# Sixteen instead of fourteen slots in the weight ring, a router built from ranks among pairs, and a first expert item that begins on half of its tokens

## The diff under test

- The expert phase's ring has 16 slots; the units of the looped item use 14 of them. The room comes from `shared_at`: the expert phase's buffers now begin over the mixers' part of the constants, and small buffers that only the mixers use moved out of `small`. The last slot's first load waits for the last use of the mixer's norm parameters.
- The router counts for each expert how many experts lie ahead of it (all pairs at once); selected are those with fewer than two ahead. Ranks in the tables are stored plus one, so that zero means "none".
- The tables of items are rows of one array, filled by one product and one reduction. They are made in five parts, which stand between the splits of the first item's units 5 to 20.
- Units 1 and 2 of the first item are split by DVE after the gather matrix, unit 2 after the low parts of the gathered tokens. The scaled residual is written by ACT instead of DVE.
- The first item's gather goes to PSUM banks 4 and 5, and PE waits for the first half of the tokens' columns ahead of unit 0 and for the second half ahead of unit 2. Fewer transposes that only keep PE busy: 14 and 8 instead of 30 and 20.

```diff
-SLOTS_A, SLOTS = 7, 14
+SLOTS_A, SLOTS = 7, 16
+
+LOOP_SLOTS = 14
...
+    if g >= LOOP_BASE:
+
+        g = LOOP_BASE - SLOTS + (g - LOOP_BASE) % LOOP_SLOTS
...
+        cat = place("cat", [P, TILES, D])
+        small = place("small", [P, 64])
+        cst_at = cursor[0]
         cst = place("cst", [P, N_CONST])
-        cat = place("cat", [P, TILES, D])
-        small = place("small", [P, 2048])
-        shared_at = cursor[0]
+
+        shared_at = (cst_at + COLS["mfox"][0] * 4 + 31) // 32 * 32
+        small_mix = place("small_mix", [P, SMALL_MIX])
...
+                    if slot == SLOTS - 1:
+
+                        sp.wait_ge(s_lnd, 2 * DEPTH)
...
-                    hold(sp, s_used, j * ITEM_UNITS + (LOOP_BASE + k - SLOTS + 1))
+                    hold(sp, s_used, j * ITEM_UNITS + (LOOP_BASE + k - LOOP_SLOTS + 1))
...
             copy_tokens(0, True)
+            nc.scalar.activation(cat[:], h[:], ACT.Copy, scale=ALPHA).then_inc(s_res, 1)
...
                     norm(3, h, ln_gb, (s_gb, 48), adds, router_copy)
-                    split(nb + U_OUT + 5)
...
-                splits(3, 6)
+                splits(3, 5)
+                if lists:
+                    lists[0]()
+                splits(6, 6)
                 gate_silu(0)
                 if before is not None:
                     add_item(before.n, column(item_cw, before))
-                splits(7, 10)
+                splits(7, 8)
+                if lists:
+                    lists[1]()
+                splits(9, 10)
                 hidden(0)
-                splits(11, 14)
+                splits(11, 11)
+                if lists:
+                    lists[2]()
+                splits(12, 14)
                 hidden_lo(0)
                 dve.wait_ge(s_sT, it.n + 1)
                 gather_matrix(column(item_rk, it, 1), it.x_big())
...
                     nc.vector.memset(ps[0:64, 5, :], 0.0).then_inc(s_zr, 1)
                 splits(15, 15)
                 gate_silu(1)
-                splits(16, 18)
+                splits(16, 16)
+                if lists:
+                    lists[3]()
+                splits(17, 18)
                 hidden(1)
-                splits(19, 22)
+                splits(19, 19)
+                if lists:
+                    lists[4]()
+                splits(20, 22)
...
-            nc.vector.memset(item_rk, -1.0)
-            nc.vector.memset(ftab, 0.0)
-            link(nc.vector.memset(item_cw, 0.0))
+            nc.vector.memset(tab, 0.0)
+            nc.vector.tensor_copy(vals[:, 4, :], c("iota8"))
...
-            link(nc.vector.tensor_tensor(lg, ps[:, 0:TILES, 0:N_EXP], b_rt.unsqueeze(1).to_broadcast(e16), ALU.add))
-
-            def first_largest(logits, largest, onehot):
-                link(nc.vector.tensor_reduce(largest.rearrange("p t e -> p (t e)"), logits, AX, ALU.max))
-                link(nc.vector.tensor_tensor(eq, logits, wide(largest), ALU.is_equal))
-                link(nc.vector.tensor_tensor(eq, eq, cols("first"), ALU.mult))
-                link(nc.vector.tensor_reduce(fi.rearrange("p t e -> p (t e)"), eq, AX, ALU.min))
-                link(nc.vector.tensor_tensor(onehot, cols("first"), wide(fi), ALU.is_equal))
-
-            first_largest(lg, m1, oh1)
-            link(nc.vector.scalar_tensor_tensor(lg2, oh1, -3e38, lg, ALU.mult, ALU.add))
-            first_largest(lg2, m2, oh2)
-            nc.vector.tensor_tensor(sel, oh1, oh2, ALU.add).then_inc(s_sel, 1)
-            nc.vector.tensor_tensor(dd, m2, m1, ALU.subtract).then_inc(s_rd, 1)
-            split(MOE_BASE + 2)
+            link(nc.vector.tensor_tensor(logits, ps[:, 0:TILES, 0:N_EXP], b_rt.unsqueeze(1).to_broadcast(e16), ALU.add))
+            other, own = logits.unsqueeze(2).to_broadcast(e288), logits.unsqueeze(3).to_broadcast(e288)
+            lower = c("lower").rearrange("p (a b) -> p a b", a=N_EXP).unsqueeze(1).to_broadcast(e288)
+            nc.vector.tensor_tensor(pair_gt, other, own, ALU.is_gt)
+            link(nc.vector.tensor_tensor(pair_eq, other, own, ALU.is_equal))
+            link(nc.vector.tensor_tensor(pair_eq, pair_eq, lower, ALU.mult))
+            link(nc.vector.tensor_tensor(pair_gt, pair_gt, pair_eq, ALU.add))
+            link(nc.vector.tensor_reduce(ahead, pair_gt, AX, ALU.add))
+            link(nc.vector.tensor_scalar(sel, ahead, 1.5, None, ALU.is_lt))
+            dve.sem_inc(s_sel, 1)
+
+            link(nc.vector.tensor_scalar(oh1, ahead, 0.0, None, ALU.is_equal))
+            link(nc.vector.tensor_tensor(oh2, sel, oh1, ALU.subtract))
+            link(nc.vector.tensor_tensor(ahead, oh2, oh1, ALU.subtract))
+            link(nc.vector.tensor_tensor(ahead, ahead, logits, ALU.mult))
+            nc.vector.tensor_reduce(dd.rearrange("p t e -> p (t e)"), ahead, AX, ALU.add).then_inc(s_rd, 1)
             dve.wait_ge(s_rk, 1)
             link(nc.vector.tensor_tensor(rkm, ps[:, 6, 0:TILES * N_EXP].rearrange("p (t e) -> p t e", t=TILES), sel, ALU.mult))
-            link(nc.vector.tensor_scalar(rkm, rkm, -1.0, None, ALU.add))
             gather_matrix(lambda t: rkm[:, t, 0:1], True)
             nc.vector.tensor_copy(cnt, ps[:, 7, 0:N_EXP])
-            nc.vector.tensor_scalar(cat[:], h[:], ALPHA, None, ALU.mult)
-            dve.wait_ge(s_re, 1)
-            link(nc.vector.tensor_scalar(w1, ee, 1.0, None, ALU.add))
-            link(nc.vector.reciprocal(w1, w1))
-            link(nc.vector.tensor_tensor(w2, w1, ee, ALU.mult))
-            link(nc.vector.tensor_tensor(cwe, oh1, wide(w1), ALU.mult))
-            link(nc.vector.tensor_tensor(eq, oh2, wide(w2), ALU.mult))
-            link(nc.vector.tensor_tensor(cwe, cwe, eq, ALU.add))
-
-
-            link(nc.vector.scalar_tensor_tensor(key, cnt, 8.0, c("tie"), ALU.mult, ALU.add))
-            link(nc.vector.tensor_tensor(pair, key.unsqueeze(1).to_broadcast(e88), key.unsqueeze(2).to_broadcast(e88), ALU.is_gt))
-            link(nc.vector.tensor_reduce(rank, pair, AX, ALU.add))
-            link(nc.vector.tensor_tensor(at_pos, rank.unsqueeze(1).to_broadcast(e88),
-                                         c("posrank").unsqueeze(2).to_broadcast(e88), ALU.is_equal))
-
+            split(MOE_BASE + 1)
             tokens_lo(0, None)
-
-            def pick(dst, values):
-                link(nc.vector.tensor_tensor(pair, at_pos, values.unsqueeze(1).to_broadcast(e88), ALU.mult))
-                link(nc.vector.tensor_reduce(dst, pair, AX, ALU.add))
-
-            for t in range(TILES):
-                pick(item_rk[:, t, 0:N_EXP], rkm[:, t, :])
-                pick(item_cw[:, t, 0:N_EXP], cwe[:, t, :])
-            pick(ftab[:, 0:N_EXP], c("iota8"))
-            pick(ov, cnt)
-
-            nc.vector.tensor_tensor(ov2[:, 0:N_EXP], ov, c("cap"), ALU.is_gt)
-            nc.vector.tensor_tensor(ov2[:, N_EXP:TWICE], ov, c("cap2"), ALU.is_gt)
-
-            for i, name in enumerate(("cap", "cap2")):
-                o = N_EXP * i
-                nc.vector.scalar_tensor_tensor(rkc[:, :, o:o + N_EXP], item_rk[:, :, 0:N_EXP], 1.0, cols(name), ALU.add, ALU.subtract)
-                nc.vector.tensor_copy(cwc[:, :, o:o + N_EXP], item_cw[:, :, 0:N_EXP])
-                ins = nc.vector.tensor_copy(fic[:, o:o + N_EXP], ftab[:, 0:N_EXP])
-            link(ins)
-            link(nc.vector.tensor_tensor_scan(inc, ov2, ov2, 0.0, ALU.add, ALU.max))
-            link(nc.vector.tensor_tensor(exc, inc, ov2, ALU.subtract))
-            o4 = [P, OVER, TWICE]
-            link(nc.vector.tensor_tensor(osel, exc.unsqueeze(1).to_broadcast(o4), c("overj").unsqueeze(2).to_broadcast(o4), ALU.is_equal))
-            link(nc.vector.tensor_tensor(osel, osel, ov2.unsqueeze(1).to_broadcast(o4), ALU.mult))
-
-            def pick_over(dst, values):
-                link(nc.vector.tensor_tensor(oprod, osel, values.unsqueeze(1).to_broadcast(o4), ALU.mult))
-                link(nc.vector.tensor_reduce(dst, oprod, AX, ALU.add))
-
-            for t in range(TILES):
-                pick_over(item_rk[:, t, N_EXP:POSITIONS], rkc[:, t, :])
-                pick_over(item_cw[:, t, N_EXP:POSITIONS], cwc[:, t, :])
-            pick_over(ftab[:, N_EXP:POSITIONS], fic)
-            link(nc.vector.tensor_scalar(item_rk[:, :, N_EXP:POSITIONS], item_rk[:, :, N_EXP:POSITIONS], -1.0, None, ALU.add))
-
-            link(nc.vector.tensor_scalar(ftab[:, 0:1], inc[:, TWICE - 1:TWICE], 1.0, None, ALU.add))
-            nc.vector.tensor_copy(itab[:, 0:POSITIONS + 1], ftab).then_inc(s_tab, 1)
-
-            item(Item(0), None, 3)
+            split(MOE_BASE + 2)
+
+            def weights():
+
+                dve.wait_ge(s_re, 1)
+                link(nc.vector.tensor_scalar(w1, ee, 1.0, None, ALU.add))
+                link(nc.vector.reciprocal(w1, w1))
+                link(nc.vector.tensor_tensor(w2, w1, ee, ALU.mult))
+                nc.vector.tensor_tensor(oh1, oh1, wide(w1), ALU.mult)
+                link(nc.vector.tensor_tensor(oh2, oh2, wide(w2), ALU.mult))
```

(35 more changed lines are left out.)

## The program it belongs to

```python
def moe_ffn(h, w_router, b_router, w_gate, w_up, w_down):
    hf = h.reshape(B * S, D)                                   # 256 x 1024
    logits = (hf @ w_router) + b_router                        # 256 x 8
    top_v, top_i = lax.top_k(logits, TOP_K)                    # 2 of 8
    top_w = jax.nn.softmax(top_v, axis=-1)
    combine = jnp.sum(jax.nn.one_hot(top_i, N_EXPERTS) * top_w[..., None], axis=1)
    out = jnp.zeros_like(hf)
    for e in range(N_EXPERTS):                                 # D_FF = 3584
        out = out + combine[:, e:e + 1] * swiglu(hf, w_gate[e], w_up[e], w_down[e])
    return out

def reference(...):
    h = layer_norm(x, ln_in_g, ln_in_b)
    for l in range(DEPTH):                                     # 2
        h = layer_norm(ALPHA * h + token_mixers(h, l, ...), ln_mix_g[l], ln_mix_b[l])
        y = moe_ffn(...) if l % 2 else swiglu(...)
        h = layer_norm(ALPHA * h + y, ln_ffn_g[l], ln_ffn_b[l])
    return h
```

## The kernel as it stood

| | before |
|---|---|
| median of 3 runs | 1654.53 us (1654.35 to 1659.11) |
| the profiled execution's own time | 1653.32 us |
| its span in the profile | 1651.5 us |
| mean granted TensorE clock | 0.973 |
| PE / PEld / DVE / ACT / POOL busy | 94% / 69% / 58% / 45% / 2% |
| HBM read | 471.50 MB, 286 GB/s over the span |

### Profiler output for the unedited kernel

The page is one execution under the profiler, slowest core; times in us unless marked ns, Lnnn a source line. Parts: engine busy times, 40 slices in busy tenths (PEclk is TensorE's granted clock), DMA queues, the critical chain, the costliest instruction groups (busy, mean ns, idle before and its releaser), DMA issues.

```text
span 1651.5 us, 18668 instructions
## 1 busy us (share of the span) xinstructions
PE 1557.0 (94%) x7600; PEld 1140.1 (69%) x7600; DVE 963.3 (58%) x904; ACT 738.5 (45%) x678; POOL 40.2 (2%) x30
## 2 busy tenths in 40 slices
PE   5999888999998999979899999999999999999996
PEld 3977777788886887867788436885368853688633
DVE  5547667455556546666899206993069930599403
ACT  3356654333433446653577105771057720477201
POOL 0000040000000000031000000000000000000000
PEclk9998989999999998989999999999999999999998
DMA  8353254455552452246699999999999999999994
GB/s 306 118 204 115 89 194 163 161 196 178 181 199 104 145 213 103 80 175 252 268 367 374 356 426 425 426 426 397 427 425 426 425 400 426 426 425 426 412 425 190
DMA packets 67013, 473.76 MB, mean 287 GB/s; under 512 B 8064, under 2 KB 8192, under 8 KB 10096
## 3 DMA queue, kind: packets, MB, share of 16 engines
q1 hardware_dynamic: 66096, 467.95, 70.9%
q0 software_dynamic: 832, 4.63, 0.8%
HBM read 471.50 MB, written 1.05 MB: 286 GB/s over the span
## 4 chain that ended last, share of the span: by engine, by line
PE 80%; DVE 9%; DMA 5%; ACT 3%; issue 2%; POOL 1%; SPq 0%; DVEq 0%; ACTq 0%; POOLq 0%
PE ps L1530 20%; PE ps L1531 19%; PE ps L1532 19%; PE ps L1873 11%; DMA raw_a<-in_w_item 4%; PE ps L1907 3%; DVE lo_a L987 2%; PE ps L1847 2%; PE ps L1836 1%; PE ps L1880 1%; ACT w_hi L662 1%; PE ps L1696 1%; PE ps L1560 1%; DMA raw_a<-in_w_mix 1%; DVE small L1003 1%
## 5 line engine op out<-in xcount | busy, mean ns | idle before, releaser
L987 DVE TENSOR_TENSOR lo_a<-raw_a,w_hi 128x2048 fp32r<-128x2048 f32 (+2 forms) x117 | 252.2, 2160 | 199.1 <-ACT w_hi L662 198.1
L662 ACT ACTIVATE w_hi<-raw_a 128x2048 fp32r<-128x2048 f32 (+2 forms) x117 | 209.5, 1796 | 180.0 <-PE ps L1532 174.5
L1530 PE MATMUL ps<-w_hi,act_hi 128*128 128x512 f32 (+1 forms) x640 | 254.8, 398 | 24.3 <-DVE act_lo L1053 11.4
L1531 PE MATMUL ps<-lo_a,act_hi 128*128 128x512 f32 (+1 forms) x640 | 249.8, 390 | 0.0
L1532 PE MATMUL ps<-w_hi,act_lo 128*128 128x512 f32 (+1 forms) x640 | 249.2, 389 | 0.0
L1328 DVE TENSOR_TENSOR lo_a<-raw_a,w_hi 128x2048 fp32r<-128x2048 f32 x81 | 184.3, 2289 | 19.7 <-ACT w_hi L898 18.8
L1530 PE MATMUL ps<-w_hi,x_hi 128*128 128x512 f32 x448 | 177.5, 396 | 9.0 <-DVE lo_a L1328 7.2
L898 ACT ACTIVATE w_hi<-raw_a 128x2048 fp32r<-128x2048 f32 x81 | 155.4, 1918 | 62.5 <-PE ps L1532 58.0
L1328 DVE TENSOR_TENSOR lo_b<-raw_b,w_hi 128x2048 fp32r<-128x2048 f32 x72 | 164.4, 2289 | 21.0 <-ACT w_hi L898 21.0
L1532 PE MATMUL ps<-w_hi,x_lo 128*128 128x512 f32 x448 | 174.6, 390 | 0.0
L898 ACT ACTIVATE w_hi<-raw_b 128x2048 fp32r<-128x2048 f32 x72 | 138.6, 1925 | 52.8 <-PE ps L1532 52.8
(11 more groups left out here) (254 smaller groups left out, 2228.9 us busy)
## 6 DMA issues: line engine op xcount, KB each, us to landing
raw_a<-in_w_item SPq DMA_DIRECT2D x210, 1024.0 KB, 11.4
raw_b<-in_w_item SPq DMA_DIRECT2D x144, 1024.0 KB, 14.7
raw_a<-in_w_mix SPq DMA_DIRECT2D x60, 1024.0 KB, 4.9
raw_w<-in_w_item SPq DMA_DIRECT2D x24, 1024.0 KB, 15.5
raw_a<-in_w_mix SPq DMA_DIRECT2D x8, 512.0 KB, 3.8
ln_gb<-in_ln_mix POOLq DMA_DIRECT2D x2, 1024.0 KB, 5.0
cst<-in_consts SPq DMA_DIRECT2D x1, 1178.0 KB, 20.1
h<-in_x SPq DMA_DIRECT2D x2, 512.0 KB, 8.0
```

The lines of the kernel that those rows point to most:

```text
L662: nc.scalar.activation(w_hi[:, HI_SLOT[g], 0:n], raw(slot)[:, 0:n], ACT.Copy).then_inc(s_hi, 1)
L987: nc.vector.tensor_tensor(w_lo(slot)[:, 0:n], raw(slot)[:, 0:n], w_hi[:, HI_SLOT[g], 0:n].bitcast(F32), ALU.subtract).then_inc(s_lo, 1)
L1530: nc.tensor.matmul(dst, xh, wh, start=start, stop=False)
L1531: nc.tensor.matmul(dst, xh, wl, start=False, stop=False)
```

## Timing with the edit

About level: a run takes 0.22% less time than it did.

The changed kernel takes 1649.26 us (median of 20 runs, 1646.87 to 1651.8), the kernel before 1652.18 us (20 runs, 1648.52 to 1659.11). The ratio is 0.9978, with a 95% interval of 0.9968 to 0.9987: faster by 0.2%, 3 to 4 us. Forecast were 1638 us and 16 us less.

A forecast was written before the change was run, and what follows sets the result against it. The weight stream was taken to bound the kernel from the end of the first item on. Router minus 7.5, ring minus 4.9 and dips minus 4 us sum to 16.4 us off 1654.5: 1638 us, range 1632 to 1648.

The forecast's parts named there:

- the weight stream sets the time: From the end of the first item on, the stream at 426 GB/s, 2.46 us per unit, was to set the time.
- two more units in the ring: End of the first item, ring full and stream standing still: 16 slots let two more units lie ahead, minus 4.9 us.
- dips in the stream: Later big items, ring briefly full (397 instead of 426 GB/s): two dips mostly vanish, the looped item's stays, minus 4 us.
- The router's terms: Router to first item: PE work starts about 7 us earlier; with the tables' gain and DVE's charge, minus 7.5 us.
- two DVE splits of 2.2 us each: Router: splits of 2.21 us ahead of the logits and 2.2 us ahead of the gather matrix leave the path.
- 3.1 us of transposes: Router: 16 fewer of the 30 warming transposes, 0.2 us each, save 3.1 us, partly hidden.
- the strongest way to be wrong: Half clock through gather and first units, table parts stalling splits, dips from the queue: about 1660 us; no own chance given.
- Tables: First item, unit 3: PE ran dry while DVE made tables for some 7.5 us; ending that returns 2 to 3 us.
- the parts between the splits: First item: the five table parts add about 7 us to a busy DVE; 2 us charged against the gain.

## Looking back

### Why the prediction was wrong

The prediction took 16.4 us off; 3 to 4 us came (1652.2 to 1649.3 us, ratio 0.9978, 0.9968 to 0.9987), 5.2 us between the two profiles.

- **The main cause: the bound was misnamed.** The prediction said that from the end of the first item on the weight stream sets the time, and took 4.9 us for two more units in the ring and 4 us for dips in the stream, 8.9 of 16.4 us. PE sets it. With the bytes of the stream halved, and the work of every engine kept, the kernel took 1649.42 us (1649.26 with all bytes), and each pair of a small and a big item 209.5 us, to about 0.1 us as before the halving. With a third of the big items' matmuls left out it took 1630.66 us. The stream needs 84 x 2.46 = 206.6 us for a pair, and a pair takes 209.5 us. The stream is a close second, and that is what misled: 426 GB/s and a DMA share of 1.00 look like the limit.
- **The rows before said so.** Two signs were read past. PE was busy 40.00 of 40 us also where the items are small; where the stream is the limit (the kernel with fewer matmuls) PE shows 33 to 34 of 40 in many stretches. And the stream halted at the end of big items (34 GB/s at 915 to 920, 397 GB/s over 1120 to 1160): it was waiting for PE to free slots. I took the halts for a loss of the stream's time that a deeper ring returns; a ring that fills up in every round says instead that its reader is the slower side. What a deeper ring can return is the time that PE waits for weights, and that was small: PE stood 1.74, 1.82 and 2.05 us at the start of the three later big items before, and 1.32 us at each after, with all bytes or half of them. That is 1.65 us in all, and the three pairs became 1.35 us shorter. With 14 slots put back alone they grew by 0.5 us together, and the waits were 1.32, 1.81 and 1.59 us.
- **The router's terms were too large, and the clock took most of the gain back.** Predicted: the first item starts 7 us earlier, by two DVE splits of 2.2 us each taken off its path and by 3.1 us of transposes that only keep PE busy. It started 1.8 us earlier. The granted clock was 0.50 (1.2 GHz) for 20.5 us, from 771 to 791 us, against 10.2 us in two parts before. PE had waited 1.4 to 1.5 us for the norm just ahead, in both kernels, but before the change 30 transposes in a row followed, and the clock came back at 778. With 30 and 20 transposes put back alone, the half clock lasted 3.4 us in the profile, and the first unit started 18.5 us after the first logits matmul, against 25.1 us before the change and 23.3 us with it: 6.6 us gained, and 4.8 us of them lost by dropping the transposes. That 6.6 is near the forecast 7 is luck. 3.3 us of it come from the clock: the same first logits and 30 transposes took 6.9 for 8.6 us, the gather 3.70 for 5.33 us. From the second logits to the gather it took 6.2 us for 8.0, so the two splits and the shorter router on DVE gave 1.85 us together, not 4.4; the first split had run beside the second logits (both from 780.6 or 780.8 to near 782.8 us). The last 1.5 us are PE's wait behind the gather, gone as the first item begins on half of its tokens, a term that the sum did not have.
- **The transposes were counted as 3.1 us of pure cost,** and the clock only as the strongest way to be wrong. That sentence named the right cause, but put it to a slower kernel, and gave it no share in the sum. The Trainium skill, TensorE: Matmul & The Clock Gate, Part 1, says that the throttled state is the default and activity releases it. The traces agree: behind 30 transposes the clock came back 6.8 us after it had fallen, behind 14 of them it stayed at half for 20.5 us.
- **Tables: the sign was right.** Predicted were 2 to 3 us back for no longer holding up unit 3, less 2 us for the parts between the splits. PE's wait at unit 3 had been 1.60 us; it is gone, and within the first item 1.5 us came. With the five parts put together ahead of unit 3 the first item took 4.7 us longer, and the kernel 1654.3 us, ratio to the kernel before 0.9993 (0.9978 to 1.0007): without this placement no gain clear of the noise would be left.
- **What stays open.** With 14 slots the waits at the big items were shorter than before the change (4.72 against 5.61 us in all); no run shows why. How much of the 4.8 us of the clock would be seen in the total is not settled either. The kernel with 30 and 20 transposes took 1649.03 us, the changed one 1649.26 us, in different runs; and in five of its ten runs the mean clock was as low as with 14 and 8 (0.969 or 0.970, against 0.972 or 0.973 in the others), so more transposes do not keep the clock every time.

### What to carry to other kernels

When two resources both look full, find out which one waits. A stream that halts for free slots once per round is waiting for its reader. Do not add up the halts of the stream, add up the waits of the reader: here the halts promised 8.9 us, the waits of PE held 1.65 us. Marks that recur (here the gathers, 209.9 us apart) compared with the bytes between them (206.6 us) give the margin in one division. Look at what runs beside a step before counting its removal in full: two splits of 2.2 us gave 1.85 us with all else on that path. Matmuls that only keep TensorE busy can be worth more than they cost on a serial path: 16 plus 12 of them removed saved some 3 us of transposes, and most steps behind them took twice as long, 23.3 instead of 18.5 us up to the first item.

### What the runs showed of the hardware

- One core's weight stream runs at 425 to 426 GB/s for 680 us on end (920 to 1600 us, with fewer matmuls); where it is not the limit it shows the same 425 to 427 GB/s outside its halts. The Trainium skill, Perfetto Trace Analysis, Roofline, puts the ceiling of a single core's 16 DMA engines at about 435 GB/s; these traces agree within 3%.
- The half clock can outlast the wait ahead of it many times: behind a wait of some 1.5 us and with 14 instead of 30 transposes PE spent 20.5 us at 1.2 GHz in four of the five profiles with 14 and 8 transposes; in the fifth, with the halved stream, 13.7 us with full clock in between. With 30 and 20 it was 10.2 us in the kernel before and 3.4 us with them put back. A transpose of 128 x 128 float32 takes 0.22 us at half and 0.11 to 0.12 us at full clock.
- When PE ran dry for 3.5 us behind the tables in one block, the clock fell to half once more, for 3.4 us, some 13 us into the first item. A wait of 1.6 us at the same place in the kernel before left it at full.
